# Queries of all heads projected as rows and turned; keys copied by halves; next head's key products around a head's last steps

### What does this kernel compute?

```python
proj = x @ w_in[l]
da_q, da_k, da_v, rw_cols, gate_cols = _split_cols(proj, IN_SPLITS)
o = _diff_attention(da_q.reshape(B, S, 8, 2, 64), da_k.reshape(B, S, 8, 2, 64),
                    da_v.reshape(B, S, 8, 128), lam, rel_bias)
...
logits = einsum('bqhcd,bkhcd->bhcqk', qb, kb) * scale + bias   # causal mask, then
p = softmax(logits, axis=-1)
attn = p[:, :, 0] - lam * p[:, :, 1]
out = einsum('bhqk,bkhd->bqhd', attn, vb)                      # then RMS norm per head
```

### Which lines change?

The query weights are loaded as eight items of 128 input rows by all 1024 columns instead of one item per head. After the keys of head 0, all queries of the own tokens are projected as rows (banks 2 and 3), scaled by VectorE into the buffer of the turned maps, turned by TensorE, and copied by ScalarE. The head loop has no query product. Keys are copied out of PSUM half by half, the keys of head 0 begin before all value banks are emptied, and a head's first key products and the next head's scores stand between the two turns of its maps. The product by the values and the norm of the output are moved into the next head. The maps are turned through one bank instead of two.

```diff
--- before.py
+++ after.py
@@ -290,17 +290,15 @@
             item(("V", 1, q), w_in[:, 2 * q:2 * q + 2, 2 * D + GROUP:3 * D], (2, GROUP))
         for h in range(DA_HEADS):
             item(("K", h), w_in[:, :, D + h * P:D + (h + 1) * P], (KT, P))
-            item(("Q", h), w_in[:, :, h * P:(h + 1) * P], (KT, P))
+            for k in range(KT) if h == 0 else ():
+                item(("Q", k), w_in[:, k:k + 1, 0:D], (1, D))
         item("lora", w_in[:, :, LW0:LG0], (KT, P))
         item(("gate", 0), w_in[:, :, LG0:LG0 + P], (KT, P))
         item(("gate", 1), w_in[:, :, GATE0 - P:GATE0], (KT, P))
 
-        def ahead(kind, h):
-
-            if h < DA_HEADS:
-                return at[kind, h]
-            return {("K", DA_HEADS): at["lora"], ("Q", DA_HEADS): at["gate", 0], ("K", DA_HEADS + 1): at["gate", 1]}.get(
-                (kind, h))
+        def ahead(h):
+
+            return [at["K", h]] if h < DA_HEADS else [at["lora"]] if h == DA_HEADS else [at["gate", 0], at["gate", 1]]
 
         split = Split(nc, sem, items, [n % 4 for n in range(len(items))], 3)
         split.take_raw(ctx, 4)
@@ -308,7 +306,7 @@
 
         vtok = sb("v_tokens", [P, NT, D])
         kT = sb("keys", [P, 2, S])
-        qT = sb("queries", [P, 2, OWN])
+        qT = sb("queries", [P, DA_HEADS, OWN])
         prob = sb("prob", [P, 2, S])
         grid = prob[:, :, :].rearrange("p a n -> p (a n)").rearrange("p (h k) -> p h k", k=NEAR)
         attn = m.own_r[:, :, :].rearrange("p a n -> p (a n)")
@@ -338,7 +336,7 @@
         rel_mm, frow_out, frow_stored, grid_in, flip_mm, bias_out = (
             sem(n) for n in ("rel_mm", "frow_out", "frow_stored", "grid_in", "flip_mm", "bias_out"))
         lam_summed, lam_exped = sem("lam_summed"), sem("lam_exped")
-        k_out, q_out = sem("k_out"), sem("q_out")
+        keys_half, k_out, q_rows, q_turned, q_out = sem("keys_half"), sem("k_out"), sem("q_rows"), sem("q_turned"), sem("q_out")
         scores, maxed, exped, combined = sem("scores"), sem("maxed"), sem("exped"), sem("combined")
         turned, turned_out = sem("attn_turned"), sem("attn_turned_out")
         out_mm, out_rstd, out_normed = sem("out_mm"), sem("out_rstd"), sem("out_normed")
@@ -400,46 +398,60 @@
                     if single or k % 2:
                         last.then_inc(split.used, 1)
 
-            def channels(n, out, tokens):
-
-                wh, wl = split.parts(n)
+            def project_gate(j, k0, k1):
+
+                split.ready(pe, at["gate", j])
+                wh, wl = split.parts(at["gate", j])
+                tokens = slice(S - 2 * P, S)
+                for k in range(k0, k1):
+                    last = product(nc, PS[:, 5 + j, 0:2 * P], (wh[:, k], wl[:, k]), (xh[:, k, tokens], xl[:, k, tokens]), k == 0,
+                                   k == KT - 1)
+                if k1 == KT:
+                    last.then_inc(split.used, 1)
+
+            def project_keys(key, half, k0=0, k1=KT):
+
+                split.ready(pe, at[key])
+                wh, wl = split.parts(at[key])
+                tokens = slice(half * HALF, (half + 1) * HALF)
+                for k in range(k0, k1):
+                    last = product(nc, PS[:, half, :], (wh[:, k], wl[:, k]), (xh[:, k, tokens], xl[:, k, tokens]), k == 0,
+                                   k == KT - 1)
+                if k1 == KT:
+                    last.then_inc((keys_half, split.used)[half], 1)
+
+            def project_queries():
+
                 for k in range(KT):
-                    last = product(nc, out, (wh[:, k], wl[:, k]), (xh[:, k, tokens], xl[:, k, tokens]), k == 0,
-                                   k == KT - 1)
-                return last
-
-            pe.wait_ge(v_out[0], NT)
-            pe.wait_ge(v_out[1], NT)
-            pe.wait_ge(rel_in, 48)
-            mm(PS[0:DA_HEADS, 4, 0:WIN], rel[:, :], pick[:, :], start=True, stop=True).then_inc(rel_mm, 1)
-
-            def project_gate(j):
-
-                split.ready(pe, at["gate", j])
-                channels(at["gate", j], PS[:, 5 + j, 0:2 * P], slice(S - 2 * P, S)).then_inc(split.used, 1)
-
-            def project_keys(key, half):
-
-                split.ready(pe, at[key])
-                last = channels(at[key], PS[:, half, :], slice(half * HALF, (half + 1) * HALF))
-                if half:
+                    split.ready(pe, at["Q", k])
+                    wh, wl = split.parts(at["Q", k])
+                    for half in range(2):
+                        hs = slice(half * HALF, (half + 1) * HALF)
+                        last = product(nc, PS[:, 2 + half, :], (xh[:, k, OWN0:S], xl[:, k, OWN0:S]),
+                                       (wh[:, 0, hs], wl[:, 0, hs]), k == 0, k == KT - 1)
                     last.then_inc(split.used, 1)
 
-            def project_query(h):
-                split.ready(pe, at["Q", h])
-                channels(at["Q", h], PS[:, 5 if h else 2, 0:OWN], slice(OWN0, S)).then_inc(split.used, 1)
+            def turn_queries():
+
+                for half in range(2):
+                    pe.wait_ge(q_rows, 2)
+                    for t in range(4):
+                        h = 4 * half + t
+                        last = turn(PS[:, 2 + half, t * P:(t + 1) * P], attnT[:, h * P:(h + 1) * P], m.c(C_IDENT))
+                    last.then_inc(q_turned, 1)
 
             def score(h):
-                pe.wait_ge(k_out, h + 1)
-                pe.wait_ge(q_out, h + 1)
+
+                pe.wait_ge(k_out, 2 * h + 2)
                 if h:
-                    pe.wait_ge(turned_out, 2 * h)
+                    pe.wait_ge(combined, h)
                 else:
+                    pe.wait_ge(q_out, 2)
                     pe.wait_ge(bias_out, 4)
                 for half in range(2):
                     for c in range(2):
                         rows = slice(DA_HD * c, DA_HD * c + DA_HD)
-                        last = mm(PS[:, 4 + 2 * c + half, :], qT[rows, h % 2, :],
+                        last = mm(PS[:, 4 + 2 * c + half, :], qT[rows, h, :],
                                   kT[rows, h % 2, half * HALF:(half + 1) * HALF], start=True, stop=True)
                         if half:
                             last.then_inc(scores, 1)
@@ -450,13 +462,20 @@
                     pe.wait_ge(out_stored, h)
                 turn(PS[:, 2, 2 * P:3 * P], onorm[:, :], m.c(C_IDENT)).then_inc(out_turned, 1)
 
-            def turn_maps(h):
-                pe.wait_ge(combined, h + 1)
-                for r in range(2):
-                    for t in range(4):
-                        last = turn(PS[:, 3 + r, t * P:(t + 1) * P], attn[:, (4 * r + t) * P:(4 * r + t + 1) * P],
-                                    m.c(C_IDENT))
-                    last.then_inc(turned, 1)
+            def turn_map(h, r):
+
+                if r == 0:
+                    pe.wait_ge(combined, h + 1)
+                    if h:
+                        pe.wait_ge(turned_out, 2 * h)
+                    else:
+                        pe.wait_ge(q_out, 2)
+                else:
+                    pe.wait_ge(turned_out, 2 * h + 1)
+                for t in range(4):
+                    last = turn(PS[:, 3, t * P:(t + 1) * P], attn[:, (4 * r + t) * P:(4 * r + t + 1) * P],
+                                m.c(C_IDENT))
+                last.then_inc(turned, 1)
 
             def attend(h):
                 if h:
@@ -468,9 +487,14 @@
                               start=t == 0, stop=t == NT - 1)
                 last.then_inc(out_mm, 1)
 
-            for half in range(2):
-                project_keys(("K", 0), half)
-            project_query(0)
+            pe.wait_ge(v_out[0], NT // 2 + 1)
+            project_keys(("K", 0), 0)
+            pe.wait_ge(v_out[0], NT)
+            pe.wait_ge(v_out[1], NT)
+            pe.wait_ge(rel_in, 48)
+            mm(PS[0:DA_HEADS, 4, 0:WIN], rel[:, :], pick[:, :], start=True, stop=True).then_inc(rel_mm, 1)
+            project_keys(("K", 0), 1)
+            project_queries()
             pe.wait_ge(const_in, 16)
             pe.wait_ge(grid_in, 16)
             for h in range(DA_HEADS):
@@ -478,20 +502,37 @@
                           stop=True)
                 if h % 2:
                     last.then_inc(flip_mm, 1)
+            turn_queries()
+
+            def next_key(h):
+                return ("K", h + 1) if h + 1 < DA_HEADS else "lora"
+
+            def begin_keys(h):
+
+                pe.wait_ge(k_out, 2 * h + 1)
+                project_keys(next_key(h), 0, 0, 2)
+
+            begin_keys(0)
+            score(0)
             for h in range(DA_HEADS):
-                score(h)
-                pe.wait_ge(k_out, h + 1)
-                for half in range(2):
-                    project_keys(("K", h + 1) if h + 1 < DA_HEADS else "lora", half)
-                    if h and half == 0:
-                        turn_output(h - 1)
-                turn_maps(h)
+                project_keys(next_key(h), 0, 2, 4)
+                if h:
```

(130 more changed lines are left out.)

### What does the profiler show before the change?

The page is one execution under the profiler, slowest core; times in us unless marked ns, Lnnn a source line. Parts: engine busy times, 40 slices in busy tenths (PEclk is TensorE's granted clock), DMA queues, the critical chain, the costliest instruction groups (busy, mean ns, idle before and its releaser), DMA issues. The chain is left out here.

```text
span 1100.4 us, 29941 instructions; the slowest of 8 cores (1091.9 to 1100.4 us)
## 1 busy us (share of the span) xinstructions
PE 1012.5 (92%) x11288; PEld 775.3 (70%) x11288; DVE 609.5 (55%) x986; ACT 501.1 (46%) x783; POOL 267.9 (24%) x686
## 2 busy tenths in 40 slices
PE   7998999999799999998999999998888998779995
PEld 6776787878587666776777777776667866657773
DVE  4121356565263554555555555556676468578886
ACT  4111143434454534453454445353665355557773
POOL 0100000000005445544455455455650000000000
PEclk9998999999899998998999999999999999989998
DMA  8711313120244112222222222114677389759990
GB/s 230 158 39 39 82 39 78 39 58 1 58 120 105 25 35 40 40 43 46 43 46 44 45 43 42 36 27 124 187 254 235 96 259 341 241 172 309 307 332 29
DMA packets 149163, 123.36 MB, mean 112 GB/s; under 512 B 71280, under 2 KB 120192, under 8 KB 149024
## 3 DMA queue, kind: packets, MB, share of 16 engines
q1 hardware_dynamic: 146672, 113.79, 37.6%
q0 software_dynamic: 1920, 6.09, 2.5%
q10 hardware_dynamic: 432, 1.57, 0.4%
HBM read 114.61 MB, written 6.83 MB: 110 GB/s over the span
## 5 line engine op out<-in xcount | busy, mean ns | idle before, releaser
L257 PE MATMUL PS<-x_high,high 128*128 128x512 f32 (+2 forms) x544 | 220.5, 405 | 5.6 <-DVE low L244 5.5
L258 PE MATMUL PS<-x_low,high 128*128 128x512 f32 (+2 forms) x544 | 199.6, 367 | 0.0
L259 PE MATMUL PS<-x_high,low 128*128 128x512 f32 (+2 forms) x544 | 199.6, 367 | 0.0
L244 DVE TENSOR_TENSOR low<-late_raw,high 128x1024 fp32r<-128x1024 f32 (+1 forms) x105 | 125.5, 1206 | 45.4 <-ACT high L238 43.0
L257 PEld LDWEIGHTS PS<-x_high,high 128*128 128x128 f32 x544 | 104.0, 191 | 38.0 <-issue 16.4
L238 ACT CAST high<-late_raw 128x1024 fp32r<-128x1024 f32 (+1 forms) x105 | 107.3, 1033 | 43.0 <-PE PS L259 38.1
L244 DVE TENSOR_TENSOR low<-raw,high 128x1024 fp32r<-128x1024 f32 (+1 forms) x54 | 65.2, 1207 | 103.8 <-ACT high L238 103.5
L259 PEld LDWEIGHTS PS<-x_high,low 128*128 128x128 f32 x544 | 104.3, 192 | 17.6
L2020 POOL TENSOR_TENSOR substitution_term<-blocks_inverted,blocks 64x15 f32<-64x15 f32 (+7 forms) x240 | 85.5, 356 | 117.9 <-DMA blocks<-maps_out 85.2
L258 PEld LDWEIGHTS PS<-x_low,high 128*128 128x128 f32 x544 | 104.6, 192 | 9.8 <-issue 0.5
L2022 POOL TENSOR_TENSOR blocks_inverted<-blocks_inverted,substitution_term 64x15 f32<-64x15 f32 (+7 forms) x240 | 92.9, 387 | 35.3 <-POOL substitution_term L2020 1.4
(11 more groups left out here) (323 smaller groups left out, 1989.0 us busy)
## 6 DMA issues: line engine op xcount, KB each, us to landing
raw<-in_w_in SPq DMA_DIRECT2D x50, 512.0 KB, 4.9
late_raw<-in_w_ffn_in SPq DMA_DIRECT2D x25, 512.0 KB, 8.2
late_raw<-in_w_in SPq DMA_DIRECT2D x16, 512.0 KB, 13.0
late_raw<-in_w_ckv SPq DMA_DIRECT2D x15, 512.0 KB, 8.5
more_raw<-in_w_ffn_in SPq DMA_DIRECT2D x15, 512.0 KB, 7.7
late_raw<-in_w_ffn_out SPq DMA_DIRECT2D x15, 512.0 KB, 8.6
maps_out<-update_maps SPq DMA_DIRECT2D x32, 128.0 KB, 4.2
late_raw<-in_w_co SPq DMA_DIRECT2D x8, 512.0 KB, 11.9
```

Source lines behind the costliest of these rows:

```text
L244: self.nc.vector.tensor_tensor(low, self.view(self.raw, self.raw_of[n], shape), high, ALU.subtract).then_inc(self.lo_out, 1)
L257: mm(out, left[0], right[0], start=start, stop=False, skip_group_check=shared)
L258: mm(out, left[0], right[1], start=False, stop=False, skip_group_check=shared)
L259: return mm(out, left[1], right[0], start=False, stop=stop, skip_group_check=shared)
```

### What were the times without the change?

| | |
|---|---|
| time, median of 3 runs | 1101.94 us (1100.12 to 1103.1) |
| the profiled execution | 1102.01 us |
| its span on the slowest core (core 6) | 1100.4 us |
| spans of the 8 cores | 1091.9 to 1100.4 us |
| mean granted TensorE clock, core 6 | 0.974 |
| busy: TensorE, VectorE, ScalarE, GpSimd | 92%, 55%, 46%, 24% of the span |
| attention stage | the first 275 us or so of the span; values are projected until about 101 us |

### Faster or slower?

Faster: a run takes 0.84% less time than it did.

The changed kernel took 1092.07 us (median of 4 runs, 1091.84 to 1094.53) against 1102.13 us before: ratio 0.9916, 95% interval 0.9887 to 0.9946. It is 10.1 us faster.

What follows compares the result with a forecast made beforehand. TensorE was taken to bound the stage; -9.8 us for query products, +3 for stalls and detours, -2.5 and -2 at the entry and -1 at the second wait gave -12.3 us: 1089.5 us, range 1083 to 1096.

Steps and rivals of the forecast that it cites:

- The cheaper query products: Query projection on TensorE: 21.7 us of narrow products removed, 10.9 us of rows and about 1 us of turns added, 9.8 us less.
- The order of the heads: Head loop: about 15.8 us per head, softmax hidden, its maps ready about 11.5 us after scores began, wanted at about 14.
- the danger: Heads: softmax, keys' copies and weight splits don't fit, TensorE waits some 3 us each, 24 us back, about 1113 us; slower 0.05.
- Stalls at the query items: New query items before the heads: 2 us of stalls allowed, plus 1 us for rows and turns passing through VectorE and ScalarE.
- The entry: Start of head 0's keys: about 2.5 us of idle time and some 2 us of lower clock go; second wait shrinks perhaps 1 us.
- The sum: Whole kernel: -9.8 + 3 - 2.5 - 2 - 1 = -12.3 us, giving 1089.5 us; faster 0.90.
- stages whose code is unchanged: Later stages, after the changed one: they keep the offset, with no further gain or loss forecast.

### Why was the prediction right, and where it missed?

The forecast was 1089.5 us with a range of 1083 to 1096, faster by 12.3 us; measured were 1092.07 us, faster by 10.1. The main cause of the gain is the one that was named, with a condition that was not: the queries of all heads as rows take 48 products of 512 columns in place of 192 of 128 and are gone from the heads, and the new order of the heads keeps TensorE busy in what is left. From the first scores to the next stage this saves 19.3 us. Ahead of the first scores 12.3 us are lost again, so the stage gives 7.0 us.

**The cheaper query products: right.** A head's 24 narrow products took 2.7 us, 0.113 us each, against 0.23 us for one with four times the columns. A head fell from 18.5 to 15.9 us, and from the first scores to the next stage the change is -19.3 us on the mean of eight cores; the forecast implies -20.3 (seven heads at 2.7 us, and six key products of 0.23 us moved ahead of the first scores). Two small things lie in the -19.3 besides: on six of eight cores the first scores of the kernel before ran at the lower clock (3.68 us on the slowest core, 1.99 after the change), and at the end of the stage the changed kernel idles 0.91 us for the norm of the last head's output. The page "TensorE: Matmul & The Clock Gate" of the Trainium skill (section "Back-to-back issue gap") has about 81 ns for a product of 128 columns and about 131 ns for one of 512 in a stream with weight loads. The order agrees, the sizes don't (113 and 227 ns here, for rounded float32), and the measurement decides.

**The order of the heads: taken for granted, and the condition of the gain.** The forecast assumed heads of 15.8 us with everything hidden, and named as the danger that softmax, the keys' copies and the weight splits would not fit. Softmax was hidden (maps ready 11.6 us after the scores began, wanted at 13.9), and so were the copies, but only by the new order. With the queries as rows and the old order kept, TensorE idled 1.86 us per head for the turned maps, which ScalarE copied behind a key copy and a weight rounding, and the clock fell in some heads: a head took 18.6 us on the mean, the next stage began at 292.1 us instead of 281.7, and the kernel was not faster than before (ratio 1.006, 0.9996 to 1.0123). The narrow query products had stood in just that gap. Copying the maps ahead of the rounding brought the head to 17.0 us; the changed order, where key products and the next head's scores stand there, brings it to 15.9. From the first scores to the next stage this is 153.2, 143.0 and 135.6 us, so 10.2 of the 17.6 us come from ScalarE's queue alone. The new order with the narrow products kept was not run. By the trace it would have had nothing to fill: in the kernel before TensorE was busy for all 18.5 us of a head at the full clock.

**Stalls at the query items: the term that was mis-sized.** 3 us were allowed for stalls and detours; TensorE idled 5.3 us before the seventh item (mean of eight cores, 4.2 to 6.4), and then 8 to 12 query products ran at 1.2 GHz, on the slowest core 5.26 us for 2.7 us of work; the next key item cost 1.2 us more. On the slowest core that is 10.1 us in all (6.4, 2.5 and 1.2). The first scores came 12.3 us later than before, where the forecast implies about 8. The forecast had looked at VectorE's part of an item's split (1.2 us forecast, 1.23 measured), and not at the item's load. The seventh item's load can't be asked for until VectorE has freed one of four raw buffers (116.5 us on the slowest core), and it then shares the DMA engines with the 1 MB load of the bias grid: the seventh item's load took 7.4 to 9.7 us, and 3.8 to 4.7 us with a grid of 128 KB. With that small grid the longest wait was 1.7 us and the first scores came 3.8 us earlier; with a fifth raw buffer it was 2.7 us and they came 3.2 us earlier. This agrees with the page "DMA: Bandwidth & Descriptors" of the Trainium skill (section "Issuing engines are not separate DMA queues"): transfers started by SyncE and by GpSimd run on the same 16 engines and interleave.

**The entry: right where it was looked at, nothing in the sum.** The keys of head 0 begin before all value banks are emptied. The idle time there fell by 2.3 us (2.5 forecast) and the clock stayed up. But with the old entry put back the next stage began at 274.0 us (six cores) against 274.7. Beginning the keys early puts the bias row behind half of the keys and so the grid's load later, while the query loads are asked for sooner, and the two meet; with the old entry the grid had landed before the seventh item's load was asked for. What was gained at 102 us was lost at 122.

**The sum.** The changed stage gave 7.0 us on the mean of the cores, not 12.3. The other part of the measured 10.1 us lies in stages whose code is unchanged (-3.5 us on the mean, all of it less idle time of TensorE). A second profile of the changed kernel took 811.2 us there on the four cores with a granted clock of 0.97 to 0.98, against 810.7 in the first (same clock) and 814.2 before, so the shorter time came twice. But the kernel before has one trace, and no run tests what moved it; it is not put down to the change. The total came nearer to the forecast than the reasoning earned; as far as these runs show, that is luck.

### What carries over to other kernels?

Work that is removed from a busy engine may have been the cover of another engine's copies: look up, in the timeline, what runs on the other engines while it executes, and put something else into the gap. A faster sequence of products needs its loads sooner: count when each buffer comes free and what else is in the DMA queues then, not only the cost of the split. Where a wait ends with a load, an earlier start upstream may only move the wait.

### What did the runs show of the hardware?

After a gap the products did not only start late. After 6.4 us of idle time twelve of them ran at a granted clock of 0.50; in the kernel with rows alone an idle time of 1.9 us in each head was followed in some heads by scores of 2.73 us instead of 1.99, and in others not; with the turned maps copied first, idle times of 0.92 us left the scores at 1.99 us. The page "TensorE: Matmul & The Clock Gate" of the Trainium skill (section "What's actually happening") has 1.2 GHz as the default that activity lifts to 2.4 GHz, and these runs agree.

The price of a product does not follow its columns. In these traces products of 128 columns stand 0.113 us apart, those of 256 columns (the gates, at the end of the stage) 0.12 us, and those of 512 columns 0.227 us.
